# Routing with largest-eight and position instructions, rank ahead of the token weights, and products in TensorE's waits

## The chip, the cores and the metric

The kernel runs on one core of a Trainium2 chip. The metric is the device time of one execution in microseconds (us), as the median of several runs. The profile is one execution taken by the hardware profiler.

## The reference

The kernel computes a decoder trunk of two layers for 256 tokens of 1024 features, in float32, and a last RMSNorm. A layer is a mixer (stick-breaking attention, latent attention and a dilated attention, merged by gates, with a projection back and a residual) followed by a mixture of experts. The change lies in the mixture of experts:

```
t = rmsnorm(x, g_ffn)                                    # 256 x 1024
group_logits  = t @ w_group_router + b_group_router      # 4 groups
expert_logits = t @ w_expert_router + b_expert_router    # 16 experts, 4 per group
g_top   = argmax(group_logits);  p_group = softmax(group_logits)[g_top]
in_group = expert_logits of group g_top                  # 4 values
top_logit, top_i = top_k(in_group, 2);  top_p = softmax(top_logit)
combine[token, expert] = p_group * top_p for the two chosen experts, else 0
hid = silu(t @ w_gate[e]) * (t @ w_up[e])                # width 256 per expert
out = sum over e of (hid * combine[:, e]) @ w_down[e]
```

## The kernel before, in words

Everything is written out by hand as five instruction streams (TensorE `pe`, VectorE `dve`, ScalarE `act`, GpSimd `pool`, SyncE `sp`), ordered by semaphores alone. Each engine runs its stream in program order. Tokens lie in two tiles of 128 partitions. The helper `chain` on VectorE makes the next instruction wait for the one it is given (a linked step); the helper `full(name)` waits for a bank of PSUM that TensorE has filled.

The mixer ends with the addition of the projection into `xt` (L1007, L1009), one tile after the other. Then the mixture of experts of a layer goes as follows.

ScalarE squares both tiles with a running sum (L446) and then makes `xhi`, the high part of each tile (L620); GpSimd computes the reciprocal root of the mean square and then `xlo = xt - xhi` (L772). TensorE transposes the tiles (L1496), VectorE evicts them with the gain into `hTf` (L1017, four instructions), and TensorE multiplies them with the router weights, 32 products of 20 columns (L1507), into one bank for each tile.

VectorE evicts the logits (L1023, 4 group and 16 expert columns together), and finds the first largest of a row with `first_largest` (L1036 to L1041): a maximum, a comparison with it, a product with falling numbers, a maximum again and another comparison. It is used for the group, for the first expert and, with the first one masked (L1057), for the second. Then `hot` (L1060) marks both experts of each token and releases TensorE's five rank products (L1515), which count how many earlier tokens chose an expert. `token_weights` (L1066 to L1077) follows on VectorE, with two exponentials on ScalarE (L623, L624) in it, and writes `tokw`. After it `ranked` makes `slot_of` from the ranks (L1083), the largest count (L1086), and subtracts one (L1087).

`one_pass` is the work of the experts. An expert has 64 places. `select(g)` (L1110) compares `slot_of` with the numbers of the places and writes the selection matrix `sel` of four experts. TensorE gathers the tokens of these experts with `gather` (L1533, 8 products for each of 4 banks), each bank evicted by VectorE into `xg` (L1121). `place_weights` (L1543, 64 products of 2 columns) brings the token weights into the order of the places, VectorE copies them to `scomb` (L1155), and ScalarE's tanh needs them. For each pair of experts follow `gate_up` (L1561, 32 products of 512 columns), tanh and two products on VectorE (L630, L1126, L1130), a transpose, `down` (L1588) and `scatter` (L1603, L1604), a step behind each other, with two of the next group's gathers in each step. The gathers and the other fills share three banks of PSUM in turn, so a fill waits until VectorE has emptied the third one before it. SyncE loads the weights of the experts in units of 1 MB into a ring of 15 places, each refilled when TensorE has used it.

Of the kernel before, what the change touches and what calls it, by code (L numbers as in the profile page):

```python
# [102 lines left out]
for _name, _n in (("ident", 128), ("ones", 128), ("minus_half", 4), ("freq64", 1), ("freq96", 1),  # L103
                  ("signed64", 1), ("signed96", 1), ("before", 128), ("later", 128), ("iota", 128),
                  ("sb_mask", 256), ("mla_mask", 384), ("dil_mask0", 384), ("dil_mask1", 768),
                  ("first4", 4), ("first16", 16)):
# [10 lines left out]
DVE_LAYER_STEPS = 58  # L117
# [3 lines left out]
def build(nc, x, positions, mix_weights, moe_weights, params, g_final, constants, out):  # L121
# [4 lines left out]
    F32, F32R, I32 = mybir.dt.float32, mybir.dt.float32r, mybir.dt.int32  # L126
# [41 lines left out]
    stat, _ = place("stat", [P, 64])  # L168
    zero, _ = place("zero", [1, 1])
# [53 lines left out]
    logits, _ = place("logits", [P, TILES, GROUPS + EXPERTS])  # L223
# [6 lines left out]
    ghot, _ = place("ghot", [P, TILES, GROUPS])  # L230
# [17 lines left out]
    with ctx:  # L248
# [24 lines left out]
        def pj(name):  # L273
# [55 lines left out]
                                                     sem("x_slots"))  # L329
        out_ready, waits_carried = sem("out_ready"), sem("waits_carried")  # L330
# [93 lines left out]
        def _(act):  # L424
# [12 lines left out]
            def squares(mixed=None, final=None, start=False):  # L437

                for t in range(TILES):
                    if start:  # L440
                        act.wait_ge(x_landed[t], 16)
                    if mixed is not None:
                        act.wait_ge(x_mixed, mixed + t)
                    if final is not None:
                        act.wait_ge(fills_taken, final + t)
                    act.activation((hn if mixed is None else sq_dump)[:, t, :], xt[:, t, :], ACT.Square,  # L446
# [10 lines left out]
            for layer in range(DEPTH):  # L457
# [224 lines left out]
        def _(pool):  # L682
# [44 lines left out]
            for layer in range(DEPTH):  # L727
# [50 lines left out]
        def _(dve):  # L778
# [24 lines left out]
            slink(dve.memset(zero[:, :], 0.0))  # L803
            dve.wait_ge(params_landed, 16)
# [3 lines left out]
            for layer in range(DEPTH):  # L808
# [204 lines left out]
                for c in range(4):  # L1013
# [13 lines left out]
                dve.wait_ge(pj_dve, layer * PJ_TOTAL["dve"] + pj_emptied("logits")[1])  # L1027
                group_logits = logits[:, :, 0:GROUPS]
# [5 lines left out]
                def first_largest(hot, values, top, tmp, n):  # L1034

                    chain(dve.tensor_reduce(stat[:, top:top + 2], values, AX.X, ALU.max))  # L1036
                    chain(dve.tensor_tensor(tmp, values, over(top, n), ALU.is_equal))
                    order = const(f"first{n}").unsqueeze(1).broadcast_to([P, TILES, n])
                    chain(dve.tensor_tensor(tmp, tmp, order, ALU.mult))
                    chain(dve.tensor_reduce(stat[:, 34:36], tmp, AX.X, ALU.max))  # L1040
                    return dve.tensor_tensor(hot, tmp, over(34, n), ALU.is_equal)  # L1041

                chain(first_largest(ghot[:, :, :], group_logits, 32, g1[:, :, :], GROUPS))

                dve.tensor_tensor(g1[:, :, :], group_logits, over(32, GROUPS), ALU.subtract)

# [57 lines left out]
                def one_pass(r):  # L1104
# [712 lines left out]
```

## Time and profile before

| | us |
|---|---|
| median of three runs | 811.19 |
| lowest and highest | 810.5, 812.43 |
| the profiled execution | 810.97 |
| its span, first to last instruction | 809.1 |

| engine | busy, us | share of the span |
|---|---|---|
| TensorE, products | 752.1 | 93% |
| VectorE | 419.1 | 52% |
| ScalarE | 281.3 | 35% |
| GpSimd | 164.4 | 20% |

The mean granted clock of TensorE is 0.967 of full speed. A busy share says how long an engine had work, not whether the end waits for it; the chain of waits says that: it goes back from the last instruction to what released it, step by step. A timeline row gives the start of an instruction, its duration and, in brackets, how long its engine was idle before and who ended that. L1110 is line 1110 of the kernel, and in names such as `sel<-cst,slot_of` the written tile stands first.

### The profile page before, as it was taken

How to read it: one execution, taken by the hardware profiler on the slowest of the kernel's cores; microseconds unless marked ns; L12 is line 12 of the kernel's file. 1: busy time of each engine (PE TensorE's matmuls, PEld its weight loads, DVE VectorE, ACT ScalarE, POOL GpSimd, SP SyncE). 2: the span in 40 equal slices, each digit the busy share in tenths (PEclk: the TensorE clock that was granted, in tenths of full speed). 3: DMA queues.
4: the chain of work that ended last, by engine and by line, in shares of the span. 5: the costliest groups of instructions: out<-in, count | busy, mean ns of one | idle time of the engine just before them, and what ended most of it. 6: DMA issues, size and time to landing. Idle time of an engine off the chain costs nothing.

```text
span 809.1 us, 11901 instructions
## 1 busy us (share of the span) xinstructions
PE 752.1 (93%) x5062; PEld 586.7 (73%) x5062; DVE 419.1 (52%) x574; ACT 281.3 (35%) x383; POOL 164.4 (20%) x101
## 2 busy tenths in 40 slices
PE   2899999999999699999959999999999978999995
PEld 1899999999998644444449999989999866344442
DVE  2866556555474514243473756756554744144234
ACT  3484544544342001111255554454433320111112
POOL 5925695000020200000010247900001020000000
PEclk8899999999999599999989999999999988999998
DMA  8545675342379358998425456643433982699931
GB/s 336 176 139 181 186 258 192 105 156 105 128 287 388 134 208 340 397 409 360 182 73 177 177 176 208 216 157 113 149 111 134 392 352 111 265 409 382 388 161 53
DMA packets 28359, 179.42 MB, mean 222 GB/s; under 512 B 3792, under 2 KB 4368, under 8 KB 7696
## 3 DMA queue, kind: packets, MB, share of 16 engines
q1 hardware_dynamic: 24768, 173.03, 56.3%
q10 hardware_dynamic: 3536, 5.60, 2.2%
q8 instruction: 42, 0.69, 0.3%
q14 instruction: 13, 0.11, 0.0%
HBM read 174.09 MB, written 1.05 MB: 216 GB/s over the span
## 4 chain that ended last, share of the span: by engine, by line
PE 86%; DVE 8%; ACT 3%; DMA 1%; issue 1%; ACTq 0%; DVEq 0%; POOLq 0%; POOL 0%
PE ps L1233 16%; PE ps L1235 15%; PE ps L1234 15%; PE ps L1561 14%; PE ps L1588 7%; PE ps L1533 5%; PE ps L1423 3%; PE ps L1449 2%; DVE w_lo L798 2%; DMA all_params<-params 1%; PE ps L1432 1%; PE ps L1507 1%; ACT w_hi L430 1%; DVE xt L1139 1%; PE ps L1603 1%
## 5 line engine op out<-in xcount | busy, mean ns | idle before, releaser
L1233 PE MATMUL ps<-hT_hi,w_lo 128*128 128x256 f32 (+1 forms) x704 | 204.2, 290 | 4.9 <-DVE hT_lo L842 3.9
L798 DVE TENSOR_TENSOR w_lo<-raw,w_hi 128x2048 fp32r<-128x2048 f32 x72 | 170.7, 2379 | 60.4 <-ACT w_hi L430 58.7
L1234 PE MATMUL ps<-hT_lo,w_hi 128*128 128x256 f32 (+1 forms) x704 | 200.2, 284 | 0.0
L1235 PE MATMUL ps<-hT_hi,w_hi 128*128 128x256 f32 (+1 forms) x704 | 200.1, 284 | 0.0
L430 ACT ACTIVATE w_hi<-raw 128x2048 fp32r<-128x2048 f32 x72 | 128.7, 1792 | 186.7 <-PE ps L1235 175.1
L1233 PEld LDWEIGHTS ps<-hT_hi,w_lo 128*128 128x128 f32 (+1 forms) x704 | 135.5, 192 | 9.6 <-issue 7.7
L1234 PEld LDWEIGHTS ps<-hT_lo,w_hi 128*128 128x128 f32 (+1 forms) x704 | 135.7, 193 | 0.1
L1235 PEld LDWEIGHTS ps<-hT_hi,w_hi 128*128 128x128 f32 (+1 forms) x704 | 135.6, 193 | 0.0
L1561 PE MATMUL ps<-ring,xg 128*64 128x512 f32 x512 | 113.3, 595 | 0.0
L1561 PEld LDWEIGHTS ps<-ring,xg 128*64 128x64 f32 x512 | 35.5, 137 | 66.7 <-issue 65.1
L690 POOL TENSOR_SCALAR stat<-stat 128x2 f32<-128x2 f32 x5 | 2.3, 462 | 346.0 <-ACT hn L446 290.1
L1126 DVE SCALAR_TENSOR_TENSOR hid<-th,ps 128x256 f32<-128x256 f32 x16 | 6.7, 421 | 108.8 <-ACT th L630 108.8
L630 ACT ACTIVATE th<-ps,scomb 128x256 f32<-128x256 f32 x16 | 7.6, 473 | 150.5 <-PE ps L1561 150.5
L1588 PE MATMUL ps<-ring,hidT 128*64 128x512 f32 x256 | 58.5, 598 | 0.0
L935 DVE SCALAR_TENSOR_TENSOR probs<-ps,cst 128x384 f32<-128x384 f32 (+1 forms) x24 | 16.6, 691 | 80.0 <-PE ps L1423 80.0
L767 POOL TENSOR_TENSOR merged<-merged,gates 128x512 f32<-128x512 f32 x8 | 10.3, 1302 | 193.8 <-DVE gates L960 193.6
L1146 DVE TENSOR_TENSOR y_lo<-ps,y_hi 128x512 fp32r<-128x512 f32 x32 | 22.1, 692 | 45.0 <-ACT y_hi L641 28.6
L1139 DVE TENSOR_TENSOR xt<-xt,ps 128x512 f32<-128x512 f32 x64 | 39.6, 680 | 0.0
L1588 PEld LDWEIGHTS ps<-ring,hidT 128*64 128x64 f32 x256 | 17.0, 136 | 28.5 <-issue 27.4
L1233 PE MATMUL ps<-w_hi,hT_lo 128*128 128x256 f32 x128 | 36.6, 286 | 0.0
L1234 PE MATMUL ps<-w_lo,hT_hi 128*128 128x256 f32 x128 | 36.2, 283 | 0.0
L1235 PE MATMUL ps<-w_hi,hT_hi 128*128 128x256 f32 x128 | 36.2, 283 | 0.0
(247 smaller groups left out, 1270.1 us busy)
## 6 DMA issues: line engine op xcount, KB each, us to landing
ring<-moe_weights SPq DMA_DIRECT2D x96, 1024.0 KB, 9.3
raw<-mix_weights SPq DMA_DIRECT2D x64, 1024.0 KB, 4.8
raw<-mix_weights SPq DMA_DIRECT2D x4, 384.0 KB, 3.5
cst<-constants ACTq DMA_DIRECT2D x1, 1098.0 KB, 11.0
xt<-x SPq DMA_DIRECT2D x2, 512.0 KB, 5.3
raw<-mix_weights SPq DMA_DIRECT2D x2, 512.0 KB, 13.6
out<-hn SPq DMA_DIRECT2D x2, 512.0 KB, 2.7
gfin<-g_final ACTq DMA_DIRECT2D x1, 512.0 KB, 13.1
```

Source lines behind the costliest of these rows:

```text
L430: act.activation(hi[:, 0:width], raw[:, slot, 0:width], ACT.Copy).then_inc(split_hi, 1)
L798: dve.tensor_tensor(lo[:, 0:width], raw[:, u % RAW_SLOTS, 0:width], hi[:, 0:width].bitcast(F32), ALU.subtract).then_inc(split_lo, 1)
L935: chain(dve.scalar_tensor_tensor(out=probs[:, j % 2, 0:w], in0=SC[:, 0:w], scalar= (MLA_QK if kind == "mla" else HEAD) ** -0.5, in1=mask, ...
L1139: dve.tensor_tensor(xt[:, t, cols], xt[:, t, cols], bank_, ALU.add).then_inc(fills_taken, 1)
L1146: dve.tensor_tensor(y_lo[:, cols], Y[:, cols], y_hi[:, cols].bitcast(F32), ALU.subtract).then_inc(y_ready, 1)
L1233: pe.matmul(out_, lhs[1], rhs[0], start=start, stop=False, **kw)
L1234: pe.matmul(out_, lhs[0], rhs[1], start=False, stop=False, **kw)
L1235: return pe.matmul(out_, lhs[0], rhs[0], start=False, stop=stop, **kw)
L1423: ins = pe.matmul(SC[:, lo:lo + n], q_, k_, start=True, stop=True)
L1533: ins = pe.matmul(bank_[:, i * 4 * CAP:(i + 1) * 4 * CAP], part[:, t, c * P:(c + 1) * P], sel[:, t, 4 * g:4 * g + 4, :].rearrange("p e s - ...
L1561: ins = pe.matmul(GU[p % 2][e * CAP:(e + 1) * CAP, :], xg[g % 2][:, 4 * i + k, at_:at_ + CAP], units[e][:, k, :], start=(i, k) == (0, 0), ...
L1588: ins = pe.matmul(Y[e * CAP:(e + 1) * CAP, n * 512:(n + 1) * 512], hidT[:, f, e * CAP:(e + 1) * CAP], ring[(6 * p + 4 + e) % RING][:, f * ...
```

## The change

Finding the largest: `first_largest` is gone. The group logits go to a tile of their own, eight columns wide, whose last four hold -3e38 from the start, and the expert logits to another, so the logits are evicted in four instructions in place of two. A largest-eight instruction (`max`) for each tile gives the eight largest values of a row in falling order, and a position instruction (`max_index`) gives their positions. The one-hot tiles come from comparing the positions with constants. The second expert is position 1 of the same answer.

Order on VectorE: `xlo` is made there, behind the `hTf` evictions, no longer on GpSimd. `ranked` follows `top_two` directly, then `select(0)`, and only then `token_weights`, the largest count (`counted`), the evictions of the first gathers, and the three other selections. `slot_of` keeps its one, and the places are compared with 1 to 64 in place of 0 to 63.

TensorE: eight products of 128x512 into a bank whose content is not used are issued once the logits are evicted, ahead of the wait for `hot`, and four more behind the rank products. `place_weights` follows the first `gate_up`. ScalarE squares and copies tile by tile.

```diff
-                squares(mixed=layer * TILES + 1)
                 for t in range(TILES):
+                    act.wait_ge(x_mixed, layer * TILES + t + 1)
+                    act.activation(sq_dump[:, t, :], xt[:, t, :], ACT.Square,
+                                   accum_out=stat[:, t:t + 1]).then_inc(squares_ready, 1)
                     act.activation(xhi[:, t, :], xt[:, t, :], ACT.Copy).then_inc(xhi_ready, 1)
...
-                for t in range(TILES):
-                    pool.wait_ge(xhi_ready, layer * TILES + t + 1)
-                    pool.tensor_tensor(xlo[:, t, :], xt[:, t, :], xhi[:, t, :].bitcast(F32),
-                                       ALU.subtract).then_inc(xlo_ready, 1)
...
+                for t in range(TILES):
+                    dve.wait_ge(xhi_ready, layer * TILES + t + 1)
+                    dve.tensor_tensor(xlo[:, t, :], xt[:, t, :], xhi[:, t, :].bitcast(F32),
+                                      ALU.subtract).then_inc(xlo_ready, 1)
                 dve.wait_ge(rstd_ready, layer * 2 + 2)
                 full("logits")
                 for t, acc in enumerate((pj("logits"), OV)):
-                    ins = dve.scalar_tensor_tensor(out=logits[:, t, :], in0=acc[:, 0:GROUPS + EXPERTS],
-                                                   scalar=stat[:, 4 + t:5 + t], in1=param("bias"),
+                    dve.scalar_tensor_tensor(out=group_logits[:, t, 0:GROUPS], in0=acc[:, 0:GROUPS],
+                                             scalar=stat[:, 4 + t:5 + t], in1=param("bias")[:, 0:GROUPS],
+                                             op0=ALU.mult, op1=ALU.add).then_inc(groups_ready, 1)
+                for t, acc in enumerate((pj("logits"), OV)):
+                    ins = dve.scalar_tensor_tensor(out=logits[:, t, :], in0=acc[:, GROUPS:GROUPS + EXPERTS],
+                                                   scalar=stat[:, 4 + t:5 + t], in1=param("bias")[:, GROUPS:],
                                                    op0=ALU.mult, op1=ALU.add)
                 ins.then_inc(pj_dve, 1)
...
+                dve.wait_ge(groups_ready, (layer + 1) * TILES)
+                for t in range(TILES):
+                    ins = dve.max(largest_g[:, t, :], group_logits[:, t, :])
+                chain(ins)
+                for t in range(TILES):
+                    ins = dve.max_index(index_g[:, t, :], largest_g[:, t, :], group_logits[:, t, :])
+                chain(ins)
+                dve.tensor_tensor(g1[:, :, :], group_logits[:, :, 0:GROUPS], both(largest_g[:, :, 0:1], GROUPS), ALU.subtract)
+                group_of = const("group").unsqueeze(1).broadcast_to([P, TILES, EXPERTS])
+                chain(dve.tensor_tensor(ghot[:, :, :], group_of, both(index_g[:, :, 0:1]), ALU.is_equal))
                 dve.wait_ge(pj_dve, layer * PJ_TOTAL["dve"] + pj_emptied("logits")[1])
...
+                dve.tensor_scalar(r2[:, :, :], ghot[:, :, :], -NEG, NEG, ALU.mult, ALU.add)
+                chain(dve.tensor_tensor(r1[:, :, :], logits[:, :, :], ghot[:, :, :], ALU.mult))
                 chain(dve.tensor_tensor(el[:, :, :], r1[:, :, :], r2[:, :, :], ALU.add))
 
                 def top_two():
 
-                    chain(first_largest(hot1[:, :, :], el[:, :, :], 40, r1[:, :, :], EXPERTS))
-                    chain(dve.scalar_tensor_tensor(out=el[:, :, :], in0=hot1[:, :, :], scalar=2 * NEG,
-                                                   in1=el[:, :, :], op0=ALU.mult, op1=ALU.add))
-                    chain(first_largest(hot2[:, :, :], el[:, :, :], 42, r1[:, :, :], EXPERTS))
+                    for t in range(TILES):
+                        ins = dve.max(largest_e[:, t, :], el[:, t, :])
+                    chain(ins)
+                    for t in range(TILES):
+                        ins = dve.max_index(index_e[:, t, :], largest_e[:, t, :], el[:, t, :])
+                    chain(ins)
+                    expert = const("iota")[:, 0:EXPERTS].unsqueeze(1).broadcast_to([P, TILES, EXPERTS])
+                    dve.tensor_tensor(hot1[:, :, :], expert, both(index_e[:, :, 0:1]), ALU.is_equal)
+                    chain(dve.tensor_tensor(hot2[:, :, :], expert, both(index_e[:, :, 1:2]), ALU.is_equal))
...
-                    dve.tensor_reduce(stat[:, 44:45], rank[:, 2 * EXPERTS:3 * EXPERTS], AX.X, ALU.max).then_inc(pj_dve, 1)
-                    chain(dve.tensor_scalar(slot_of[:, :, :], slot_of[:, :, :], -1.0, None, ALU.add))
...
-                    for g in range(GROUPS):
+                    select(0)
+                    token_weights()
+                    counted()
+                    for b in range(4):
+                        gathered(0, b)
+                    for g in range(1, GROUPS):
                         select(g)
                     count_passes()
-                    for b in range(4):
-                        gathered(0, b)
...
                 top_two()
-                token_weights()
                 ranked()
...
+            def keep_busy(n):
+
+                for _ in range(n):
+                    pe.matmul(ps[:, 7, :], m_hi[:, 0, 0:P], m_hi[:, 0:2, :].rearrange("p a b -> p (a b)"),
+                              start=True, stop=True)
...
+                pe.wait_ge(pj_dve, layer * PJ_TOTAL["dve"] + pj_emptied("logits")[1])
+                keep_busy(8)
                 pe.wait_ge(hot_ready, layer + 1)
...
                 ins.then_inc(pj_full, 1)
+                keep_busy(4)
...
-                    pe.wait_ge(tokw_ready, layer + 1)
-                    pe.wait_ge(sel_ready, r * GROUPS + GROUPS)
-                    place_weights()
                     for p in range(PAIRS):
                         gate_up(p)
+                        if p == 0:
+                            pe.wait_ge(tokw_ready, layer + 1)
+                            pe.wait_ge(sel_ready, r * GROUPS + GROUPS)
+                            place_weights()
```

## Rows read from the trace of the kernel before

**Rows 1.** The page's head: span, then busy time of each engine.

```profile
span 809.1 us, 11901 instructions
PE 752.1 (93%) x5062; PEld 586.7 (73%) x5062; DVE 419.1 (52%) x574; ACT 281.3 (35%) x383; POOL 164.4 (20%) x101
```

**Rows 2.** Chain of waits, layer 0: start us, us, engine, tile, line.

```profile
255.28 0.23 PE ps L1235
...
262.16 5.42 PE ps L1507 x32
...
274.96 0.70 DVE sel L1110
...
275.70 6.36 PE ps L1533 x32
282.06 1.96 PE ps L1543 x64
284.03 6.92 PE ps L1561 x32
```

**Rows 3.** Chain of waits, layer 1.

```profile
657.00 4.42 PE ps L1507 x32
...
669.82 5.64 PE ps L1533 x32
```

**Rows 4.** Timeline of VectorE, layer 0: start, us, line, operation, idle before.

```profile
267.69 0.38 DVE L1023 SCALAR_TENSOR_TENSOR logits<-ps,stat,par 128x20 f32<-128x20 f32 x2 [4.45 <-PE ps L1507]
...
269.11 0.17 DVE L1045 TENSOR_TENSOR g<-logits,stat 128x8 f32<-128x8 f32 x1
...
269.27 0.18 DVE L1050 TENSOR_TENSOR r<-logits,ghot 128x32 f32<-128x32 f32 x1
269.50 0.19 DVE L1052 TENSOR_TENSOR el<-r,r 128x32 f32<-128x32 f32 x1
...
272.18 0.19 DVE L1060 TENSOR_TENSOR hot<-hot,hot 128x32 fp32r<-128x32 f32 x1
...
274.44 0.18 DVE L1083 SCALAR_TENSOR_TENSOR slot_of<-ps,hot 128x32 f32<-128x32 f32 x1
...
278.06 0.67 DVE L1121 TENSOR_TENSOR xg<-ps,par 128x512 f32<-128x512 f32 x1
```

**Rows 5.** Timeline of TensorE, layer 0: rank, gather pairs at either clock.

```profile
272.43 1.24 PE L1515 MATMUL ps<-hot,exact_cst 128*128 128x16 f32 x5 [4.86 <-DVE hot L1060]
...
277.15 0.63 PE L1533 MATMUL ps<-sel,xhi 128*128 128x256 f32 x2
277.58 0.63 PE L1533 MATMUL ps<-sel,xlo 128*128 128x256 f32 x2
...
281.20 0.40 PE L1533 MATMUL ps<-sel,xhi 128*128 128x256 f32 x2
...
281.67 0.40 PE L1533 MATMUL ps<-sel,xhi 128*128 128x256 f32 x2
```

**Rows 6.** Stretches: busy per engine, granted clock (third from last), DMA share, GB/s.

```profile
263.00:264.00 1.00, 1.00 (x11) 1.00 (x10) 0.24 (x1) 0.93 (x1) 1.00 (x2) 0.92 1.00 426
...
280.00:281.00 1.00, 1.00 (x7) 1.00 (x7) 0.22 (x1) 0.00 (x0) 0.00 (x0) 0.55 0.00 0
...
659.00:660.00 1.00, 1.00 (x11) 1.00 (x10) 0.00 (x0) 0.00 (x0) 1.00 (x1) 0.89 1.03 434
...
673.00:674.00 1.00, 1.00 (x8) 1.00 (x8) 0.38 (x1) 0.00 (x0) 0.00 (x0) 0.78 0.00 0
```

**Rows 7.** Timeline of GpSimd, layer 0.

```profile
263.08 4.66 POOL L772 TENSOR_TENSOR xlo<-xt,xhi 128x1024 fp32r<-128x1024 f32 x2
```

**Rows 8.** The page's costliest groups: busy us, mean ns, idle before.

```profile
L798 DVE TENSOR_TENSOR w_lo<-raw,w_hi 128x2048 fp32r<-128x2048 f32 x72 | 170.7, 2379 | 60.4 <-ACT w_hi L430 58.7
```

**Rows 9.** Timeline of VectorE, layer 1.

```profile
661.52 0.38 DVE L1023 SCALAR_TENSOR_TENSOR logits<-ps,stat,par 128x20 f32<-128x20 f32 x2 [3.44 <-PE ps L1507]
```

**Rows 10.** A stretch of the expert stage, columns as in rows 6.

```profile
348.00:352.00 4.00, 4.00 (x20) 1.41 (x18) 2.06 (x4) 0.98 (x2) 0.00 (x0) 1.00 1.01 426
```

More of the change, by code:

```diff
@@ L105 @@
                   ("sb_mask", 256), ("mla_mask", 384), ("dil_mask0", 384), ("dil_mask1", 768),
-                  ("first4", 4), ("first16", 16)):
+                  ("group", 16)):
     CONST[_name] = (_at, _at + _n)
@@ L114 @@
 PARAM_COLS = 199
-DVE_LAYER_STEPS = 58
+DVE_LAYER_STEPS = 47
 ACT_LAYER_STEPS = 2
@@ L168, in build @@
     stat, _ = place("stat", [P, 64])
+    group_logits, _ = place("group_logits", [P, TILES, 8])
     zero, _ = place("zero", [1, 1])
@@ L222, in build @@
     slot_of, _ = place("slot_of", [P, TILES, EXPERTS])
-    logits, _ = place("logits", [P, TILES, GROUPS + EXPERTS])
+    logits, _ = place("logits", [P, TILES, EXPERTS])
+    largest_g, _ = place("largest_g", [P, TILES, 8])
+    largest_e, _ = place("largest_e", [P, TILES, 8])
+    index_g, _ = place("index_g", [P, TILES, 8], U32)
+    index_e, _ = place("index_e", [P, TILES, 8], U32)
     el, _ = place("el", [P, TILES, EXPERTS])
@@ L229, in build @@
     hot, _ = place("hot", [P, TILES, EXPERTS])
-    ghot, _ = place("ghot", [P, TILES, GROUPS])
+    ghot, _ = place("ghot", [P, TILES, EXPERTS])
     g1, _ = place("g1", [P, TILES, GROUPS])
@@ L435, in _, with squares @@
             act.dma_start(all_params[:, :, :], params.rearrange("l p n -> p l n")).then_inc(params_landed, 16)
-            def squares(mixed=None, final=None, start=False):
+            def squares(final=None, start=False):
                 for t in range(TILES):
@@ L1025, in _, with both @@
+                for t, acc in enumerate((pj("logits"), OV)):
+                    ins = dve.scalar_tensor_tensor(out=logits[:, t, :], in0=acc[:, GROUPS:GROUPS + EXPERTS],
+                                                   scalar=stat[:, 4 + t:5 + t], in1=param("bias")[:, GROUPS:],
                                                    op0=ALU.mult, op1=ALU.add)
                 ins.then_inc(pj_dve, 1)
-                dve.wait_ge(pj_dve, layer * PJ_TOTAL["dve"] + pj_emptied("logits")[1])
-                group_logits = logits[:, :, 0:GROUPS]
+                def both(a, n=EXPERTS):
+                    return a.broadcast_to([P, TILES, n])
@@ L1030, in over @@
                 def over(col, n):
                     return stat[:, col:col + 2].unsqueeze(2).broadcast_to([P, TILES, n])
[L1034 to L1041, printed above, removed]
@@ L1043, in _ @@
-                chain(first_largest(ghot[:, :, :], group_logits, 32, g1[:, :, :], GROUPS))
-                dve.tensor_tensor(g1[:, :, :], group_logits, over(32, GROUPS), ALU.subtract)
-                by_group = lambda a: a.rearrange("p t (g e) -> p t g e", e=PER_GROUP)
-                wide = lambda a: a.unsqueeze(3).broadcast_to([P, TILES, GROUPS, PER_GROUP])
-                dve.tensor_scalar(by_group(r2[:, :, :]), wide(ghot[:, :, :]), -NEG, NEG, ALU.mult, ALU.add)
-                chain(dve.tensor_tensor(by_group(r1[:, :, :]), by_group(logits[:, :, GROUPS:]), wide(ghot[:, :, :]),
-                                        ALU.mult))
+                dve.wait_ge(groups_ready, (layer + 1) * TILES)
@@ L1052, in _ @@
+                chain(dve.tensor_tensor(ghot[:, :, :], group_of, both(index_g[:, :, 0:1]), ALU.is_equal))
+                dve.wait_ge(pj_dve, layer * PJ_TOTAL["dve"] + pj_emptied("logits")[1])
+                dve.tensor_scalar(r2[:, :, :], ghot[:, :, :], -NEG, NEG, ALU.mult, ALU.add)
+                chain(dve.tensor_tensor(r1[:, :, :], logits[:, :, :], ghot[:, :, :], ALU.mult))
                 chain(dve.tensor_tensor(el[:, :, :], r1[:, :, :], r2[:, :, :], ALU.add))
                 def top_two():
-                    chain(first_largest(hot1[:, :, :], el[:, :, :], 40, r1[:, :, :], EXPERTS))
@@ L1713, in shape_constants @@
         c["signed64" if dim == HEAD else "signed96"] = np.where((i[:, None] - lo) % dim < dim // 2, -col, col)
-    c["first4"] = np.broadcast_to(np.arange(4, 0, -1), (P, 4))
-    c["first16"] = np.broadcast_to(np.arange(16, 0, -1), (P, 16))
+    c["group"] = np.broadcast_to(np.arange(EXPERTS) // PER_GROUP, (P, EXPERTS))
     c["minus_half"] = np.full((P, 4), -0.5)
```

18 lines of the change are left out of this document (11 added, 7 removed).

## The prediction

> **What bounds the kernel now.** I read the head of the page first: the profiled execution took 810.97 us for a span of 809.1 us, and TensorE was busy for 93% of it [rows 1]. So only time in which TensorE stands still, works at the lower clock, or does something that could be dropped is to be had. The chain of waits shows where that is. It runs over TensorE nearly everywhere and leaves it once per layer: after the 32 router products, the chain goes to VectorE for more than 7 us, and comes back to TensorE only with the first selection (L1110), which releases the gathers (L1533) [rows 2]. I count everything from L, the end of the router products: 262.16 + 5.42 = 267.58 in layer 0 and 657.00 + 4.42 = 661.42 in layer 1 [rows 2, 3]. The gathers start at 275.70, L + 8.12, and at 669.82, L + 8.40.
>
> In this stretch VectorE runs small linked instructions: two evictions of the logits, 21 instructions that find the largest group and the two largest experts (up to L1060, done at 272.18 + 0.19 = 272.37, L + 4.79), then the weights of the tokens, then slot_of at 274.44, then the selection [rows 4]. TensorE puts the rank products in at 272.43; they take 1.24 us and are done at 273.67, but slot_of waits another 0.77 us, because the weights stand ahead of it on VectorE [rows 4, 5].
>
> Then I read the granted clock by stretches. It leaves 1.00 in the microsecond from 263 (layer 0) and from 659 (layer 1), while the router products run. It is 0.50 (1.2 of 2.4 GHz) from there on, and is back late in the microsecond from 280 and in the middle of the one from 673 [rows 6]. Read as shares of that microsecond, the returns are at 280.9 and 673.4: 5.2 us and 3.6 us after the gathers began. At the low clock a pair of gather products takes 277.58 - 277.15 = 0.43 us, at the full clock (281.67 - 281.20)/2 = 0.235 us [rows 5]. So 32 gather products would take 16 x 0.235 = 3.76 us at the full clock, and took 6.36 and 5.64 us [rows 2, 3]. A microsecond at the low clock costs 1 - 0.235/0.43 = 0.45 us.
>
> **The change, part by part.**
>
> *The low part of x (xlo) moves from GpSimd to VectorE.* GpSimd took 4.66 us for both tiles [rows 7]. On VectorE the like instruction (L798) takes 2379 ns for 2048 columns [rows 8], so 1.19 us for each tile of 1024, 2.4 us together, behind the four hTf evictions. VectorE is idle there for 4.45 us in layer 0 and 3.44 us in layer 1 before the logits [rows 4, 9]. 1.0 us of cover is left, and the cost is nothing. Without the cover it would be up to 2.4 us a layer. The logits do not come earlier: they wait for the router products.
>
> *ScalarE squares and copies tile by tile.* The same instructions; the second tile arrives after the first copy is through. Nothing.
>
> *Evictions of the logits.* Two become four: the old pair takes 0.38 us with a mean of 0.23 each, so a second starts 0.15 us behind a first [rows 4]. They start at L + 0.11, so the last is done at L + 0.11 + 3 x 0.15 + 0.23 = L + 0.79, and the next VectorE instruction can start at L + 0.71.
>
> *Finding the largest.* The trace has no largest-eight and no position instruction. The new path is nine linked steps: largest, position, (g1, ghot), (r2, r1), el, largest, position, (hot1, hot2), hot. A linked step costs 269.50 - 269.27 = 0.23 us, a further instruction beside it (269.27 - 269.11)/2 = 0.08 us [rows 4]. For the unseen instructions on 8 and 16 columns I take these same prices, the nearest rows, and count each position call as two instructions. That gives 9 x 0.23 - 0.04 + 11 x 0.08 = 2.91 us and hot at L + 0.71 + 2.91 = L + 3.62, 1.17 us earlier than before. Bounds: below, one instruction for each position call and 0.32 us less; above, 12 instructions at the 0.67 us of a 512-column eviction [rows 4], 7.1 us more.
>
> The Trainium skill ("VectorE: DVE Perf Modes", section "Two Vector instructions with no wait between them") counts a position call as a value load and a find, two instructions. By that rule the count of two holds and the sum stays where it is; no row here shows it.
>
> *Filler products ahead of rank.* TensorE waits for the four evictions and then issues eight products of 128x512, at about L + 0.85. One takes 0.23 us at the full clock [rows 2]; at the low clock I scale by the gather pairs: 0.23 x 0.43/0.235, about 0.42. Eight take 3.4 us. The clock fell during the router products in both layers, so I take them as cold: they end at L + 4.26, after hot (L + 3.62 + 0.06). So the fillers, not VectorE, release rank: 0.6 us of what the new instructions bring is not seen. At the full clock they would take 1.8 us and hide entirely.
>
> *Ranking ahead of the weights.* Rank takes 1.24 us as before [rows 5], L + 5.50. Then slot_of with 0.05 of handover and 0.18 us, 0.03 to the next, and the first selection 0.70 us [rows 2, 4]. The subtraction of one and the maximum no longer lie ahead. The selection is done at L + 6.46 and TensorE could gather at L + 6.50.
>
> *Four fillers behind rank.* Full clock: 0.9 us, done at L + 6.4, hidden. Low clock: 1.7 us, L + 7.21, and they hold the gathers back by 0.7 us.
>
> *Weights behind the first selection.* VectorE needs 274.44 - 272.37 = 2.1 us for them [rows 4], plus 0.1 for the maximum, so the first xg eviction starts at L + 8.7 and is done at L + 9.4. The fourth gather needs that bank at L + 6.50 + 3 x 0.95 = L + 9.35 at the full clock, later at the low one. It just fits; I price it at 0 to 0.1. The three other selections (0.6 us each) follow the evictions and have the 6.92 us of the first gate products [rows 2] as cover.
>
> *Place weights behind the first gate products.* The 1.96 us [rows 2] are moved, not removed: zero. What waits for them, ScalarE's first tanh, has the second pair's gate products, another 7 us, as cover. Queued behind that tanh on ScalarE is only the second one.
>
> **The sum.** Two cases bracket it.
> Early clock: the fillers bring the full clock back by the first gather. Start of the gathers: 8.12 - 6.50 = 1.62 and 8.40 - 6.50 = 1.90; gathers: 6.36 - 3.76 = 2.60 and 5.64 - 3.76 = 1.88. Together 8.0 us.
> Late clock: only the unbroken work from the second fillers (L + 5.50) counts, and the return takes 3.6 to 5.2 us from there as it did before, L + 9.1 to L + 10.7. Start of the gathers: 0.91 and 1.19. The gathers' cold part is 1.9 to 3.5, middle 2.7, in place of 5.2 and 3.6: (2.5 + 0.9) x 0.45 = 1.5. Together 3.6 us.
> Nothing in the trace says which holds, and each layer can go its own way. I take one layer each way: 5.8 us. The profiled execution is 0.2 us below the median of 811.19, too little to matter, and I set the gain against the median: 805.4 us.
>
> **The rivals.**
> *Early clock in both layers*: 811.2 - 8.0 = 803.2. For it: eight dense products plus four span from L + 0.85 to L + 7, longer than the 3.6 and 5.2 us that it took before. Against: rank, 1.24 us of 16-column products, splits them, and the router products, of 20 columns, are the ones during which the clock was lost [rows 6].
> *Late clock in both*: 811.2 - 3.6 = 807.6. For it: that same split.
> The Trainium skill ("TensorE: Matmul & The Clock Gate", section "What's actually happening") says that the monitor does not reset with the kernel's start, so that the place of the change varies. By that rule either case can come in either layer; the two returns above, 5.2 and 3.6 us after the same event, agree.
> *The fillers cost and do nothing*: the clock returns no earlier relative to the gathers than before, only 2.1 us remain: 809.1.
> *The gain is taken back by transfers*: the expert stage moves its weights at a DMA share of 1.01 in many stretches [rows 10]. If the weights were late, the stage would keep its end: 811. Against it: no piece of the chain in that stage is a DMA, and each refill is released by TensorE's own products, so it moves along with them.
> *Slower: the new instructions are dear.* Twelve of them per layer stand in the linked chain, all ahead of hot. Before hot decides anything, 0.6 us of filler must be used up, and the 2.9 us gain of a layer after that; so it decides from 3.5/12 = 0.29 us above my 0.08, 0.37 us each. At 0.67 us each the result would be 811.2 + 2 x (7.1 - 0.6 - 2.9) = 818.4. For it: never seen in this trace. Against: all VectorE instructions here on few columns take under 0.24 us, whatever they compute.
>
> **How the numbers follow.** One layer each way 0.40 (805.4), early in both 0.22 (803.2), late in both 0.22 (807.6), fillers without effect 0.08 (809.1), taken back 0.04 (811), slower 0.04 (818). A measurement of this kernel tells 0.2%, 1.6 us, from no change; the first four lie beyond it, the fourth barely. Faster 0.90 (the 0.92 of the first four, less what of the filler case falls within 0.2%), same 0.06, slower 0.04. The range goes from a little below the early case to the filler case, 802.6 to 809.3.
>
> **What would show it.** In the profile after: hot about 3.6 us after the router products (new instructions under 0.2 us each); rank released by a filler, not by hot; slot_of straight behind rank; the gathers at L + 6.5 to L + 7.2; the granted clock back in the rank stretch or early in the gathers; the gate products directly behind the gathers with no wait for an xg eviction; the stages outside unchanged. Wrong would be: hot later than L + 4.3, a wait for xg in the fourth gather, logits late behind xlo, or a clock that is back no sooner than before.

## The result, and the profile after

| | median, us | lowest, highest | runs |
|---|---|---|---|
| before | 811.11 | 809.39, 812.67 | 12 |
| after | 804.08 | 801.1, 810.05 | 12 |

The ratio is 0.9925, with a 95% interval of 0.9908 to 0.9942: 6.1 us less, between 4.7 and 7.5. The forecast was 805.4, from 802.6 to 809.3. The changed kernel's runs lie 9 us apart, those of the kernel before 3 us. The profiled execution of the changed kernel took 806.22 us with a span of 804.4 us, so it is one of the slower ones.

The chain of waits of the changed kernel (start us, us, engine, tile, line) answers to [rows 2, 3]. L1532 are the router products, L1271 the fillers, L1542 rank, L1561 the gathers, L1589 the gate products, L1571 the place weights:

```profile
262.51 3.70 PE ps L1532 x32
...
267.01 3.78 PE ps L1271 x8
270.79 0.87 PE ps L1542 x5
271.66 1.91 PE ps L1271 x4
273.56 5.10 PE ps L1561 x32
278.66 7.02 PE ps L1589 x32
285.68 1.81 PE ps L1571 x63
...
656.03 4.54 PE ps L1532 x32
...
661.36 3.78 PE ps L1271 x8
665.14 0.69 PE ps L1542 x5
665.83 1.03 PE ps L1271 x4
666.86 4.02 PE ps L1561 x32
```

The chain, which left TensorE for 8.1 us before (from 267.58 to 275.70 in layer 0), now leaves it for 0.8 us, until the logits are evicted. After that TensorE releases itself: the fillers hold rank, and the fillers behind it hold the gathers. L is 262.51 + 3.70 = 266.21 in layer 0 and 660.57 in layer 1. The gathers start at L + 7.35 and L + 6.29, where they stood at L + 8.12 and L + 8.40 [rows 2, 3].

The timeline of VectorE in layer 0 (start, us, line, operation) answers to [rows 4]:

```profile
266.32 0.35 DVE L1030 SCALAR_TENSOR_TENSOR group_logits<-ps,stat,par 128x4 f32<-128x4 f32 x2 [0.46 <-PE ps L1532]
266.59 0.37 DVE L1034 SCALAR_TENSOR_TENSOR logits<-ps,stat,par 128x16 f32<-128x16 f32 x2
266.87 0.23 DVE L1049 MAX8 largest_g<-group_logits 128x8 f32<-128x8 f32 x2
267.13 0.09 DVE L1052 MATCH_VALUE_LOAD index_g<-largest_g,group_logits 128x8 f32 x1
267.21 0.16 DVE L1052 FIND_INDEX8 index_g<-largest_g,group_logits 128x8 uint32<-128x8 f32 x1
...
268.39 0.26 DVE L1065 MAX8 largest_e<-el 128x8 f32<-128x16 f32 x2
...
269.43 0.19 DVE L1073 TENSOR_TENSOR hot<-hot,hot 128x32 fp32r<-128x32 f32 x1
...
271.69 0.19 DVE L1097 SCALAR_TENSOR_TENSOR slot_of<-ps,hot 128x32 f32<-128x32 f32 x1 [2.00 <-PE ps L1542]
271.92 0.69 DVE L1127 TENSOR_TENSOR sel<-cst,slot_of 128x512 fp32r<-128x512 f32 x1
...
524.03 2.42 DVE L955 TENSOR_SCALAR probs<-probs,stat 128x128 f32<-128x128 f32 x2
```

hot is done at 269.62, L + 3.41. Two largest-eight instructions take 0.23 us together, and a position call is two instructions, 0.09 and 0.16 us. slot_of then stood waiting for 2.00 us: VectorE had done its part and TensorE was not there. (The last row, and the stretch from 419 below, belong to the mixer of layer 1 and are used further down.)

The granted clock by stretches (third from last column) answers to [rows 6]:

```profile
266.00:267.00 1.00, 0.20 (x2) 0.10 (x1) 0.68 (x6) 0.00 (x0) 0.00 (x0) 0.58 1.01 418
...
276.00:277.00 1.00, 1.00 (x9) 1.00 (x9) 0.19 (x1) 0.00 (x0) 0.00 (x0) 0.80 0.00 0
...
419.00:420.00 1.00, 1.00 (x8) 1.00 (x7) 0.96 (x1) 0.01 (x1) 0.00 (x0) 0.62 0.00 0
...
658.00:659.00 1.00, 1.00 (x10) 1.00 (x9) 1.00 (x2) 0.00 (x0) 0.00 (x0) 0.84 0.96 401
...
665.00:666.00 1.00, 1.00 (x7) 0.96 (x6) 0.13 (x1) 0.00 (x0) 0.00 (x0) 0.74 0.00 0
```

In layer 1 the clock was back at about 665.5, before the gathers, which took 4.02 us. In layer 0 it came back at about 276.4, and they took 5.10 us. One layer went each way.

### The profile page after: what moved, and what is told of

The parts are those of the page before. It is cut to its first block, busy times and chain, and to the rows that moved or that the text cites. A ratio compares the mean times of both kernels' runs of the same rounds, so it can differ in the third digit from the quotient of the medians.

```text
span 804.4 us, 11952 instructions
## 1 busy us (share of the span) xinstructions
PE 759.6 (94%) x5086; PEld 592.3 (74%) x5086; DVE 422.0 (52%) x579; ACT 281.5 (35%) x383; POOL 156.3 (19%) x97
## 3 DMA queue, kind: packets, MB, share of 16 engines
HBM read 174.08 MB, written 1.05 MB: 218 GB/s over the span
## 4 chain that ended last, share of the span: by engine, by line
PE 85%; DVE 7%; ACT 4%; DMA 2%; ACTq 1%; issue 1%; DVEq 0%; POOLq 0%; POOL 0%
PE ps L1252 16%; PE ps L1254 15%; PE ps L1253 15%; PE ps L1589 14%; PE ps L1616 7%; PE ps L1561 4%; PE ps L1448 3%; PE ps L1474 2%; DVE w_lo L800 2%; ACT w_hi L436 2%; DMA all_params<-params 2%; PE ps L1457 1%; PE ps L1271 1%; DVE xt L1156 1%; PE ps L1532 1%; PE ps L1631 1%
## 5 line engine op out<-in xcount | busy, mean ns | idle before, releaser
L1589 PE MATMUL ps<-ring,xg 128*64 128x512 f32 x512 | 113.3, 595 | 0.0
L1589 PEld LDWEIGHTS ps<-ring,xg 128*64 128x64 f32 x512 | 35.5, 137 | 67.0 <-issue 65.1
L773 POOL TENSOR_TENSOR merged<-merged,gates 128x512 f32<-128x512 f32 x8 | 10.3, 1293 | 192.6 <-DVE gates L963 192.3
L749 POOL TENSOR_TENSOR swapped<-swapped,tables 128x512 f32<-128x512 f32 (+2 forms) x18 | 32.3, 1794 | 33.2 <-DMA swapped<-d0k 14.6
```

The costliest lines, as they stand in the source:

```text
L749: pool.tensor_tensor(other, other, table(sin), ALU.mult)
L1589: ins = pe.matmul(GU[p % 2][e * CAP:(e + 1) * CAP, :], xg[g % 2][:, 4 * i + k, at_:at_ + CAP], units[e][:, k, :], start=(i, k) == (0, 0), ...
```

## The experiments

Medians of a run with that of the kernel before on the same chip, and the ratio with its interval. L is the end of the router products throughout.

| run | median, us | before, us | ratio, 95% |
|---|---|---|---|
| after, again | 805.32 | 811.05 | 0.9918 (0.9897 to 0.9940) |
| after, third | 805.55 | 810.86 | 0.9940 (0.9918 to 0.9963) |
| without fillers | 806.08 | 811.05 | 0.9940 (0.9928 to 0.9953) |
| without fillers, again | 804.72 | 810.86 | 0.9929 (0.9916 to 0.9941) |
| before with the new order | 808.50 | 810.24 | 0.9977 (0.9968 to 0.9986) |
| before with fillers 8 and 4 | 810.48 | 811.05 | 0.9998 (0.9988 to 1.0008) |
| before with fillers 14 and 7 | 807.81 | 810.86 | 0.9967 (0.9954 to 0.9980) |
| place weights first | 814.15 | 811.05 | 1.0047 (1.0029 to 1.0065) |
| xlo on GpSimd | 806.00 | 810.24 | 0.9943 (0.9920 to 0.9966) |
| fillers without the wait | 802.49 | 810.24 | 0.9901 (0.9884 to 0.9919) |
| the same, 8 and 2 | 802.16 | 810.24 | 0.9904 (0.9887 to 0.9922) |
| the same, 8 and 4, three early | 803.18 | 810.86 | 0.9916 (0.9895 to 0.9937) |

**The change as a yardstick, twice.** No edit.

> The changed kernel itself, on the chip of the other runs, as their yardstick. Expected: 804.1 us within 1.5 us and runs that lie further apart than those of the kernel before. If the two cases of the clock make the spread, its runs with a lower mean granted clock are the longer ones, by at most 5 us in all for two layers.

> The changed kernel once more, beside the same kernel without fillers on one chip, to settle what its twelve fillers bring. From the runs so far 804.7 us with them and 805.9 us without, the first spread over 9 us and the second over 2 us.

Measured: 805.32 and 805.55 us. With the first twelve runs there are 30 executions of the changed kernel: mean 805.2, median 805.1, from 800.1 to 811.7, standard deviation 2.9. 804.08 of the first twelve is on the low side of that. A lower mean clock goes with a longer time only loosely, so that expectation held in part: the five executions at 0.983 or above took 800.1 to 802.5 us and the one at 0.965 took 810.05 us, but the 811.7 us execution has 0.975, and so has one of 803.6 us. The spread, 11.6 us, is also more than twice the 5 us that I allowed for the clock.

**Without fillers, twice.**

```diff
-                pe.wait_ge(pj_dve, layer * PJ_TOTAL["dve"] + pj_emptied("logits")[1])
-                keep_busy(8)
...
-                keep_busy(4)
```

> The changed kernel without its filler products, all else as it is. My theory (two gains: a shorter way to the gathers, and the clock back sooner through the fillers): in the trace after, hot is done 3.4 us after the router products; rank 1.24, slot_of and the first selection bring the gathers to L + 5.7, against L + 8.1 and L + 8.4 before, 5.1 us for both layers, but the gathers run at the low clock for as long as in the kernel before. 806.0 us, 2 us longer than the changed kernel. The rival (the fillers cost and do nothing): the gathers start sooner than with fillers and nothing is lost, so 802 to 803 us, shorter than the changed kernel.

> The changed kernel without its fillers once more. My theory (the fillers bring the clock back sooner, but hold rank and the gathers where they run at the low clock, so that a little over 1 us is left of 3): 805.9 us, 1 to 1.5 us above the changed kernel. The rival (they bring nothing on average and only spread the times): no difference.

Measured: 806.08 and 804.72 us, ten executions with a mean of 805.4 and a standard deviation of 0.95. The chain of waits of the first, layer 0:

```profile
262.63 3.71 PE ps L1532 x32
...
269.79 1.25 PE ps L1540 x5
271.06 0.20 DVE slot_of L1097
271.29 0.70 DVE sel L1127
272.03 6.11 PE ps L1558 x32
278.15 7.02 PE ps L1586 x32
```

The gathers (L1558) start at L + 5.69, as reckoned, 1.7 us sooner than with the fillers in layer 0 of the profile after; but they run at the low clock and take 6.11 us. The gate products start at 278.15 against 278.66: what the fillers won there, they had paid. Over all executions, with fillers minus without is -0.2 us, and a resampling of the executions gives a 95% interval of -1.3 to 1.0. After the first pair I put 1.2 us on the fillers; the second pair took it back. So my theory of a net gain of 1 to 1.5 us fell in this run, and the rival stands: as placed here, the fillers bring nothing that can be measured on average, and they spread the times.

The profiles show how the zero comes about. In the three of the changed kernel the full clock is back 4.7 and 5.0 us after L in two of the six layers, and 9.6 to 10.3 us after it in the other four. The gate products then start at L + 10.2 and 10.3 in the first two and at L + 12.2 to 12.5 in the four. Without fillers the four layers of the two profiles have them at L + 11.3 to 11.9. So the fillers win about 1.4 us in a layer of the first kind and lose about 0.7 us in one of the second, and the second is twice as frequent here.

**The new order alone.** `ranked` before `token_weights`, one selection ahead of it, no subtraction, place weights behind the first gate products, on the kernel before:

```diff
-                token_weights()
                 ranked()
...
-                    for g in range(GROUPS):
-                        select(g)
-                    count_passes()
+                    select(0)
+                    token_weights()
+                    counted()
                     for b in range(4):
                         gathered(0, b)
+                    for g in range(1, GROUPS):
+                        select(g)
+                    count_passes()
```

> The kernel before with the new order alone: ranking ahead of the token weights, one selection ahead of them, the subtraction of one gone, the place weights behind the first gate products; the old routing instructions and no fillers. hot stays 4.8 us behind the router products; rank 1.24, slot_of and a selection follow: gathers at L + 7.1 in place of L + 8.1 and L + 8.4, 2.4 us in all, the clock as before: 808.7 us. With the run without fillers (806.1 us) this parts the order (2.4 us) from the routing instructions (2.7 us). If the order brings nothing by itself: 811.1 us.

Measured: 808.50 us, ratio 0.9977: 1.9 us, where 2.4 were expected. Without fillers the ratio is 0.9940 and 0.9929, 5.3 us in the mean, so the new routing instructions and the move of xlo to VectorE, which the run without fillers has besides, bring the other 3.4 us together. (It also squares tile by tile, but the chain from the second xt addition to the router products is the same in both kernels: 1.23, 0.14 and 1.17 us.) No run parts the two, but the traces show a share of xlo, which I had not seen. In the kernel before, VectorE's first product of two tensors, `g` at L1037, normally takes 0.17 us. In layer 1 it ran until the xlo work on GpSimd was over, 657.91 + 4.66 = 662.57:

```profile
657.91 4.66 POOL L772 TENSOR_TENSOR xlo<-xt,xhi 128x1024 fp32r<-128x1024 f32 x2
...
662.14 0.45 DVE L1037 TENSOR_TENSOR g<-logits,stat 128x8 f32<-128x8 f32 x1
```

With the new order alone it took 0.33 and 0.51 us, again up to the end of xlo, so 0.5 us of the 3.4 is time that VectorE lost beside GpSimd.

**Fillers alone, in the kernel before, twice.** The same `keep_busy(8)` and `keep_busy(4)` at the same places; then 14 and 7, without the wait for the evictions.

> The kernel before with nothing but the fillers added, eight behind the evictions of the logits and four behind rank. There hot is 4.8 us behind the router products and the weights stand behind rank, so the fillers lie in waits and hold nothing back. My theory: the gathers start as before but find the full clock sooner; at most 2.6 + 1.9 = 4.5 us, about half of it likely, 807 to 809 us. The rival (fillers do nothing for the clock): 811.1 us.

> The kernel before with fillers enough for its longer waits: fourteen right behind the router products (8 at the low clock and 6 at the full one take 4.8 us, the time until hot) and seven behind rank. With eight and four the clock came back in both layers and was lost again, as TensorE stood still for 0.6 to 1.7 us before rank and 1.4 us after it, and nothing was gained. My theory (the fillers work only where they close the waits): the gathers start up to 1 us later than before where the clock is low, but find the full clock: 807.5 to 809 us. The rival (fillers don't help this order, whatever their number): 810.5 us or more.

With 8 and 4: 810.48 us, ratio 0.9998, nothing. The profiled execution took 812.55 us and is the second slowest of eleven. TensorE's timeline, layer 0, shows why the expected 2 to 4 us did not come:

```profile
266.79 3.67 PE L1252 MATMUL ps<-m_hi 128*128 128x512 f32 x8 [0.56 <-DVE logits L1023]
272.11 0.72 PE L1523 MATMUL ps<-hot,exact_cst 128*128 128x16 f32 x5 [1.65 <-DVE hot L1060]
272.69 1.30 PE L1252 MATMUL ps<-m_hi 128*128 128x512 f32 x4
275.38 0.79 PE L1542 MATMUL ps<-sel,xlo 128*128 128x256 f32 x2 [1.39 <-DVE sel L1110]
```

And the granted clock in these stretches (third from last):

```profile
269.00:271.00 2.00, 1.46 (x4) 0.66 (x2) 1.69 (x11) 0.00 (x0) 0.00 (x0) 0.70 0.07 29
271.00:273.00 2.00, 0.89 (x6) 0.86 (x7) 1.59 (x11) 0.30 (x2) 0.00 (x0) 1.00 0.00 0
273.00:275.00 2.00, 0.99 (x4) 0.38 (x2) 1.76 (x11) 0.00 (x0) 0.00 (x0) 0.65 0.00 0
275.00:278.00 3.00, 2.62 (x12) 2.62 (x13) 2.90 (x10) 0.00 (x0) 0.00 (x0) 0.50 0.00 0
```

The full clock came back at 270.4, with the end of the eight fillers, and was lost again at about 273.6. In between TensorE had stood still for 1.65 us; the second stand, of 1.39 us, lies behind the loss. The gathers took 6.29 us, as without any filler. In layer 1 the stands are 0.58 and 1.52 us, the clock is lost at 669.6, in the second one, and the gathers take 6.80 us.

A second thing held this execution back. Its router products took only 3.70 us, and yet the gathers start at L + 9.13, where the kernel before has L + 8.12. One small VectorE instruction lasted 1.0 us longer than usual:

```profile
266.97 1.19 DVE L1037 TENSOR_TENSOR g<-logits,stat 128x8 f32<-128x8 f32 x1
```

It ends at 268.16, and the xlo work of GpSimd ends at 263.47 + 4.67 = 268.14.

With 14 and 7 the waits are shorter, and the order of the kernel before stays:

```profile
265.80 5.05 PE L1252 MATMUL ps<-m_hi 128*128 128x512 f32 x14
271.84 0.72 PE L1522 MATMUL ps<-hot,exact_cst 128*128 128x16 f32 x5 [0.99 <-DVE hot L1060]
272.42 1.87 PE L1252 MATMUL ps<-m_hi 128*128 128x512 f32 x7
275.10 0.50 PE L1541 MATMUL ps<-sel,xlo 128*128 128x256 f32 x2 [0.82 <-DVE sel L1110]
```

The gathers have 0.23 to 0.24 us for a pair from the second on, and the run took 807.81 us, 2.7 us (1.6 to 3.7) less than before. So fillers do bring the clock back and it is worth having. That the stands which they leave make the difference (0.99 and 0.82 us here, up to 1.65 us with 8 and 4) fits both traces; but the earlier start and the larger number were changed together, and no run parts them. In this run too `g` at L1037 took 1.20 and 1.05 us, up to the end of GpSimd's work.

**Place weights first.**

```diff
+                    pe.wait_ge(tokw_ready, layer + 1)
+                    pe.wait_ge(sel_ready, r * GROUPS + GROUPS)
+                    place_weights()
                     for p in range(PAIRS):
                         gate_up(p)
-                        if p == 0:
-                            pe.wait_ge(tokw_ready, layer + 1)
-                            pe.wait_ge(sel_ready, r * GROUPS + GROUPS)
-                            place_weights()
```

> The changed kernel with the place weights back ahead of the first gate products, VectorE's order unchanged. My prediction priced the move at zero. But VectorE now makes the selections 1 to 3 behind the fourth xg eviction: 0.69 + 1.9 us after the last gather. If that is so, TensorE waits 2.6 us per layer at the place weights: 809.3 us, and the move is what lets the selections be put off. The rival (the move is worth nothing by itself): 804.1 us, as the changed kernel.

Measured: 814.15 us, 3.8 us above the kernel before and 9 us above the changed kernel, worse than either theory. The chain of waits, layer 0:

```profile
274.95 5.00 PE ps L1561 x32
279.95 2.63 issue
282.58 2.11 PE ps L1571 x64
284.70 8.53 PE ps L1589 x32
```

The wait is there as reckoned, 2.63 us a layer (`issue` marks time for which the profile names no releaser): VectorE makes the selections 1 to 3 from 280.60 for 1.89 us, and the place weights start at 282.58. The rest is the clock: it was lost about 284.4, after the wait and with the place weights, the stretch from 284 to 288 has 0.57 granted, and the gate products took 8.53 us (8.27 in layer 1) in place of 7.02. That makes 2 x 2.6 + 1.5 + 1.25 = 8 of the 9 us.

**xlo on GpSimd.**

> The changed kernel with the low part of x back on GpSimd. It is ready there about 1 us after the router products and the gathers want it at L + 6.4 or later, so it releases nothing on either engine: 804.5 us, as the changed kernel. If GpSimd's work slows VectorE's small instructions or the gathers wait for it, longer.

Measured: 806.00 us, interval up to 0.9966 and down to 0.9920, around the changed kernel's 0.994 and 0.992. No effect on the time can be seen; in layer 0 GpSimd has both tiles at 268.0, and the gathers want them at 275.0. But VectorE is touched in layer 1, where the router products were short: `g` at L1054 starts at 661.17 and takes 0.56 us, up to the end of xlo on GpSimd at 657.05 + 4.66 = 661.71, where it takes 0.17 us in the profiles with xlo on VectorE. Here this costs nothing, because the fillers hold rank until 664.18 and hot is done at 663.64. In a kernel without fillers it would lie in the chain; that was not run.

**Fillers without the wait; then two fewer; then three more ahead.**

```diff
-                pe.wait_ge(pj_dve, layer * PJ_TOTAL["dve"] + pj_emptied("logits")[1])
                 keep_busy(8)
```

> The changed kernel, its eight fillers issued right behind the router products, without the wait for the evictions of the logits (the bank that they write is not read there). In the trace after they start at L + 0.8, take 3.8 us at the low clock and hold rank until L + 4.6 although hot is done at L + 3.4. My theory: they now end at L + 3.8, so rank and the gathers come 0.8 us sooner in each layer and the clock is back sooner too: 802.5 to 803.5 us. The rival (the hold of the fillers is not what matters, the clock alone is): about 804.5 us, as the changed kernel.

> The same with two fillers behind rank in place of four. At the low clock four take 1.9 us where slot_of and the selection need 1.0 us, so they hold the gathers by 0.9 us; two take 0.95 us. My theory (what a filler costs is what it lies past the end of the wait): 1 us in each layer that is at the low clock there: 801.5 to 802.5 us. The rival (fewer fillers bring the clock back later and this costs as much): as with four.

> The kernel with the fillers right behind the router products (802.3 us), and three products of 128x512 more in TensorE's wait of 0.53 us for the second tile of x, into a bank that has been read out. They take 0.7 us at the full clock, so up to 0.2 us is paid. The clock is lost somewhere in the router products, which take 3.7 us at the full clock and 5.6 us where it is lost early. My theory: the dense products keep the clock longer, and the router products stay near 3.7 us in both layers: 801 to 802 us. The rival (three products change nothing for the clock): 802.3 to 802.8 us.

Measured: 802.49, 802.16 and 803.18 us. TensorE in the first of them (chain of waits, layer 0):

```profile
262.53 3.70 PE ps L1532 x32
...
269.69 0.87 PE ps L1541 x5
270.56 1.03 PE ps L1271 x4
271.59 4.01 PE ps L1560 x32
275.61 7.01 PE ps L1588 x32
```

Rank starts at L + 3.46 and is released by hot again, no longer by a filler, and the gate products at 275.61 where the changed kernel has 278.66. The eleven executions of the runs with 8 and 4 and with 8 and 2 have a mean of 802.3 us against 805.2 of the changed kernel, and ratios to before of 0.990. This beats both kernels, by 8 us and by 3. That the number behind rank is two or four makes no difference to the times that these runs can tell (though in the profile with two, the gathers of layer 0 took 6.24 us at the low clock); nor do three products ahead of the second transposes (mean 803.1, from 799.7 to 807.4). The profiled execution of the latter had both sets of router products near 3.7 us, as the theory wants, but so had the one with 8 and 4 and no early products. That stays open.

## Why the prediction held, and where it did not

*The new instructions.* Forecast hot at L + 3.62, measured L + 3.41 and 663.97 - 660.57 = L + 3.40. The unseen instructions cost what their small neighbours cost, so the slower rival is out. The Trainium skill's statement that a position call is two instructions ("VectorE: DVE Perf Modes", section "Two Vector instructions with no wait between them") agrees with the trace: 0.09 and 0.16 us in the rows above. My argument against the slower rival, that every small VectorE instruction takes under 0.24 us whatever it computes, was wrong for this very trace: `g` in layer 1 of the kernel before took 0.45 us.

*The fillers release rank, not hot.* As forecast: they began at L + 0.80 and ended at L + 4.58, 1.2 us behind hot. I had 0.42 us for each and 3.4 for eight; the row says 3.78.

*Rank.* I took 1.24 us; behind fillers it is 0.87 at the low clock and 0.69 where the clock came back in it, since it follows on work that already runs. 1.25 us again without fillers.

*The start of the gathers.* L + 7.21 forecast for the low clock and 7.35 measured; L + 6.50 for the full clock and 6.29.

*The gathers.* 3.76 us forecast at the full clock, 4.02 measured. I had multiplied the distance of two pairs, 0.235 us, but a pair lasts 0.40 us [rows 5], and the row of 32 products ends with the last of them. The 6.36 and 5.64 us from which I took it off have that end in them, so the early case was 0.5 us too large for two layers. With the late return, 2.7 of cold time were forecast and 276.4 - 273.56 = 2.8 measured.

*xlo, and VectorE's weights ahead of the evictions.* Their cost is hidden, as forecast. The weights are hidden just so in layer 1, where three xg evictions stand back to back from 668.57 and no gather waits. What I had put at nothing is what GpSimd's xlo costs VectorE: `g` in layer 1 of the kernel before is 0.28 us longer by it. This is all the difference between L + 8.12 and L + 8.40, so the sum took it in with these rows without knowing it. With fillers in the kernel before, where the router products of layer 0 took 3.70 us, it is 1.0 us.

*Place weights behind the first gate products, priced at zero.* The sum was right and the reason incomplete: the move is what permits the selections 1 to 3 to come late. In its old place it costs 9 us.

*The step that failed* is how much the clock was worth in the sum. The 5.8 us were 2 x 2.9. By my own numbers, the gathers could have started at L + 5.9 without any filler, 4.7 us of gain for both layers, so that sum credits the fillers with 1.1 us net. Measured: 0.2 us, give or take 1.1. What was wrong in it is the one layer each way: the early return came in two layers of six, and a late one costs more than having no fillers. In turn, the shorter way is worth 5.3 us (order 1.9, instructions and xlo 3.4), a little more than the 4.7 in the sum. The two misses cancel, so that the forecast lies so close to the mean of 805.2 us is in part luck.

*What the sum did not see.* I held the router products fixed. In the traces of all runs they take between 3.70 and 5.56 us, in both kernels, by where the clock falls. And the profiled execution gives back part of its gain elsewhere. From the second xt addition to the gate products, with the place weights, it needs 20.5 and 19.2 us, against 24.4 and 22.95 before: 7.7 us less, of which 1.6 are router products. The span is only 4.7 us shorter. Most of the rest, 2.5 us, was lost in the mixer of layer 1, which the change does not touch. The changed kernel enters it 3.5 us ahead (its products of L1347 start at 410.32, the same ones before, L1322, at 413.79) and leaves it 1.0 us ahead. First, the clock is at its low level from 409.5 to 419.8, 10.2 us, against 6.8 us before, from 414.0 to 420.8; behind it the lead is 2.3 us. The end of that time in the kernel before:

```profile
420.00:421.00 1.00, 1.00 (x7) 0.97 (x7) 0.90 (x2) 1.00 (x2) 0.00 (x0) 0.58 0.00 0
```

Second, a normalisation that took 2.42 us after took 1.39 us before, in the timeline of VectorE:

```profile
526.15 1.39 DVE L952 TENSOR_SCALAR probs<-probs,stat 128x128 f32<-128x128 f32 x2
```

Neither belongs to the change. The same kernel has the normalisation with 2.42 us in two of its three profiles and with 1.40 us in the third, and without fillers it is 2.44 and 1.38 us in the two profiles. GpSimd's products stand beside it each time, and one of them takes 2.4 to 3.4 us where others of its kind take 1.3 us; which engine holds which was not tested. And the whole way from the first gate products and place weights of layer 0 to the second xt addition of layer 1 takes 373.0, 371.6 and 370.8 us in the three profiles of the changed kernel, and 370.4 us in that of the kernel before. So the execution profiled first is a slow one in a stretch that the change leaves alone.

*What stays open.* Three of the 30 executions of the changed kernel took over 810 us (810.05, 811.0, 811.7) and three more over 808, none of the ten without fillers more than 807.2. No profile fell on such an execution. The two cases of the clock, 4.4 us apart, with 3.7 us of router products, could reach from 800 to 808, not to 811.7. With the 2.2 us by which the three profiles differ in the mixer of layer 1 they would span 10.3 us of the 11.6; but the mean clock of the two longest, 0.975, is hardly below that of the others, and which wait makes them long is not known.

## What to carry to other kernels

A filler is free only up to the end of the wait that it lies in: reckon its length at the low clock, start it at the first moment that the bank allows, and look at the stands that are left between it and the work that is to profit. With stands of 1.65 us in one layer and 1.52 us in the other the clock was lost again, with 0.99 and 0.82 us it stayed. Before counting on fillers, shorten the wait itself: here that gave 5 us of 6, and in the shortened order the fillers paid only when they began 0.8 us earlier. Instructions that leave a critical chain are worth moving even where nothing is saved by the move itself, since another engine's late work may become possible by it. And work of GpSimd that is never waited for can still hold VectorE's small instructions: compare the ends of the two in the timeline.

## What the runs showed of the hardware

Largest-eight and position instructions on 8 or 16 columns cost as little as any small VectorE instruction: 0.23 to 0.26 us for two of the former, 0.07 to 0.09 and 0.16 to 0.17 us for the parts of the latter.

The granted clock, once back, can be lost again within a few microseconds: in the kernel before with 8 and 4 fillers 3.2 us after its return, with one stand of 1.65 us and the five rank products in between; with the place weights first, after a stand of 2.63 us and with 2.11 us of two-column products. The price is taken by what comes next, 1.5 us on the gate products. The Trainium skill ("TensorE: Matmul & The Clock Gate", section "What's actually happening") says that the monitor runs on by itself and does not start anew with a kernel. The traces agree with it: in the three profiles of the changed kernel the return lies 4.7 to 5.0 us after the router products in two layers and 9.6 to 10.3 us after them in four, with the same instructions in between.

A VectorE product of two tensors of 8 columns, 0.17 us by itself, took 0.33 to 1.20 us wherever it began while GpSimd's tensor subtraction (4.66 us for two tiles) was running, and ended within 0.02 us of it, in seven layers of five profiles. With the subtraction on GpSimd it is thus the longer the sooner the router products are done: 1.19 us behind router products of 3.70 us, 0.51 us behind 4.36 us, 0.17 us behind 5.42 us. The maximum, and in the changed kernel the largest-eight and position instructions ahead of it, kept their usual times beside the same GpSimd work.
